# One encoder layer on eight cores: earlier copy of the attention sums, earlier reuse of the rotary key banks

**Profile.** How to read it: one execution, slowest core, us unless ns; L and a number is a source line. 1 busy time by engine, 2 the same in 40 slices (tenths; PEclk the granted TensorE clock), 3 DMA queues, 4 the chain that set the end, 5 groups by cost and what they waited for, 6 DMA issues and landing times.

```text
span 2008.8 us, 33127 instructions; the slowest of 8 cores (2003.6 to 2008.8 us)
## 1 busy us (share of the span) xinstructions
PE 1897.4 (94%) x12002; PEld 1094.7 (54%) x12002; DVE 1000.0 (50%) x1388; ACT 753.3 (37%) x1070; POOL 187.2 (9%) x281
## 2 busy tenths in 40 slices
PE   4999989998889999999999999999999999999996
PEld 1444445554445555556666644666654566644565
DVE  3654221334664544554666631466631366643677
ACT  4622101107877777766222200122210122233565
POOL 5610000000000000001000000000000000001000
PEclk9999999999999999999999999999999999999998
DMA  9762234362004435557444444444444464444613
GB/s 224 223 131 43 44 64 80 55 121 55 29 2 87 82 75 85 88 96 130 74 74 75 76 74 82 75 77 80 73 72 77 82 107 74 68 75 82 114 44 126
DMA packets 64862, 170.57 MB, mean 85 GB/s; under 512 B 11200, under 2 KB 25792, under 8 KB 64576
## 3 DMA queue, kind: packets, MB, share of 16 engines
q0 software_dynamic: 34992, 125.58, 37.8%
q1 hardware_dynamic: 29456, 42.60, 6.9%
q10 hardware_dynamic: 256, 0.26, 0.0%
HBM read 279.29 MB, written 8.39 MB: 143 GB/s over the span
## 4 chain that ended last, share of the span: by engine, by line
PE 82%; DVE 6%; ACT 4%; issue 3%; DMA 2%; SPq 2%; DVEq 0%; POOL 0%; ACTq 0%; POOLq 0%
PE ps L375 82%; ACT big L805 4%; DVE big L1082 3%; DVE big L1094 2%; DMA big<-xo 1%; SPq L1672 1%; DMA big<-big 1%; SPq L1711 1%; DVE big L1085 0%; POOL big L1624 0%; DVE big L1091 0%; ACTq L946 0%; ACT L805 0%; ACTq L944 0%; SPq L1663 0%
## 5 line engine op out<-in xcount | busy, mean ns | idle before, releaser
L375 PE MATMUL ps<-big 128*128 128x342 bf16 (+5 forms) x12002 | 1897.4, 325 | 99.4 <-DVE big L1082 44.7
L375 PEld LDWEIGHTS ps<-big 128*128 128x128 bf16 (+1 forms) x12002 | 1094.7, 98 | 901.4 <-issue 191.4
L805 ACT ACTIVATE big<-big 128x1024 f32<-128x1024 f32 (+9 forms) x574 | 428.1, 765 | 873.7 <-DVE big L1082 682.5
L1082 DVE TENSOR_TENSOR big<-big 128x342 bf16<-128x342 f32 (+8 forms) x470 | 307.6, 676 | 158.6 <-ACT big L805 125.3
L1085 DVE SCALAR_TENSOR_TENSOR big<-big 128x1024 f32<-128x1024 f32 (+1 forms) x228 | 258.3, 1133 | 214.2 <-ACT big L805 204.6
L805 ACT ACTIVATE big<-ps 128x684 bf16<-128x684 f32 (+1 forms) x432 | 293.9, 710 | 170.6 <-PE ps L375 142.9
L1082 DVE TENSOR_TENSOR big<-ps,big 128x1026 f32<-128x1026 f32 (+7 forms) x271 | 214.3, 808 | 253.6 <-PE ps L375 230.5
L1082 DVE TENSOR_TENSOR big<-big,ps 128x342 f32<-128x342 f32 (+1 forms) x96 | 82.8, 865 | 246.2 <-PE ps L375 244.3
L1615 POOL DMA_DIRECT2D big<-wup x88 | 46.5, 528 | 544.1 <-PE ps L375 509.9
L805 ACT ACTIVATE big<-ps,big 128x512 bf16<-128x512 f32 x50 | 34.2, 686 | 139.0 <-PE ps L375 139.0
L1615 POOL DMA_DIRECT2D big<-wo x48 | 25.4, 529 | 478.2 <-PE ps L375 459.3
(11 more groups left out here) (25 smaller groups left out, 54.6 us busy)
## 6 DMA issues: line engine op xcount, KB each, us to landing
big<-wup POOLq DMA_DIRECT2D x88, 512.0 KB, 5.1
big<-wo POOLq DMA_DIRECT2D x48, 512.0 KB, 6.0
big<-wdn POOLq DMA_DIRECT2D x32, 480.0 KB, 4.9
big<-xa SPq DMA_DIRECT2D x24, 512.0 KB, 4.2
big<-xo SPq DMA_DIRECT2D x16, 512.0 KB, 11.0
big<-wg POOLq DMA_DIRECT2D x16, 512.0 KB, 12.9
big<-wdn POOLq DMA_DIRECT2D x16, 448.0 KB, 4.8
y<-big SPq DMA_DIRECT2D x32, 192.0 KB, 1.9
```

Of the source, the lines that this page charges most:

```text
L375: return pe.matmul(out, lhsT=lhsT, rhs=rhs, start=start, stop=stop)
L805: return ac.activation(out=out, in_=in_, func=func, **kw)
L1082: return ve.tensor_tensor(out=out, in0=a, in1=b, op=op)
```

**Starting point.**

| what | value |
|---|---|
| time, median of 3 runs (lowest to highest) | 2010.71 us (2009.47 to 2011.61) |
| profiled execution: its time, span of its slowest core | 2010.31 us, 2008.8 us |
| spans of the eight cores | 2003.6 to 2008.8 us |
| TensorE busy | 1897.4 us, 94% of the span |
| VectorE, ScalarE busy | 1000.0 us, 753.3 us |
| chain that ended last | TensorE 82%, VectorE 6%, ScalarE 4% |
| attention, 466 to 895 us: TensorE waits for VectorE products (line 1082) | 19.1 us, 25 times |
| the same stretch: TensorE waits for VectorE copies (line 1094) | 4.9 us, 17 times |
| the same stretch: TensorE waits for ScalarE (line 805) | 15.3 us, 34 times |
| the same stretch: ScalarE waits for TensorE | 82.0 us, 139 times |

**Reference program.**

```python
a = rms_norm(h, g_mix); z = a @ w_in             # q, k, v, gu, gv
q = apply_partial_rope(q, cos, sin)
k = apply_partial_rope(k, cos, sin)              # r1*c - r2*s, r2*c + r1*s
pr = softmax(q @ k.T * scale)                    # two score maps per head
o = (pr[0] - lam * pr[1]) @ v                    # 8 heads of 128
attn_out = rms_norm(o, g_subln) * (1 - lambda_init)
gmlp_out = spatial_gating(gu, gv, ...)
h = h + concat(attn_out, gmlp_out) @ w_out
h = h + conv_glu_ffn(rms_norm(h, g_ffn), ...)
h = h + (p @ w_ple_up) * sigmoid(rms_norm(h, g_ple) @ w_ple_gate)
return rms_norm(h, g_final)
```

**Patch.** The rotary key rows: TensorE reuses a bank pair after the last of the four products that read it (`cos`), where it waited for the sum that is formed from them (`rope ... 1`). The end of a unit: the copy of banks 4 and 5 waits for the last weighted matmul (`o`), where it waited for the 16 matmuls of the softmax sums behind it; the wait for the sums and for the previous unit's `row` matmul stands ahead of the split.

```diff
                     if blk == 3:
-                        pe.wait_ge(*d_x.at(("rope", 0, 1)))
+                        pe.wait_ge(*d_x.at(("cos", 0)))
                     elif b < 4:
...
                     if t >= 2:
                         pe.wait_ge(*d_g.at(("u", t - 2)))
                     else:
-                        pe.wait_ge(*d_x.at(("rope", 3 - t, 1)))
+                        pe.wait_ge(*d_x.at(("cos", 3 - t)))
                     own_tile((16, 24)[half] + t % 4, t, "u")
...
             def take_sums(u):
+                ve.wait_ge(*pe_o.at(("o", 16 * u + 15)))
+                if u:
+                    ve.wait_ge(*d_n.at(("sq3", u - 1)))
+                copy(XO, ps[:, 4:6, 0:NB]).then_inc(*d_n.mark(("xo", u)))
                 ve.wait_ge(*pe_o.at(("sum", 2 * u + 1)))
                 if u:
-                    ve.wait_ge(*d_n.at(("sq3", u - 1)))
                     ve.wait_ge(*pe_o.at(("row", u - 1, 1)))
-                copy(XO, ps[:, 4:6, 0:NB]).then_inc(*d_n.mark(("xo", u)))
                 split3(ps[:, 6, 0:NB], 0, ("s3", u))
```

**Outcome.** The edit saved 1.5% of the run time.

The kernel takes 1980.7 us (median of four runs) against 2010.18 us for the kernel before, measured beside it. One of the four took 2018.4 us in a slower state, with granted clocks of 0.975 to 0.992 on the cores of one die against 0.994 to 0.995 on the other, so all comparisons here use fast runs alone. They give 1980.3 us, 29.9 us less; the ratio is 0.9851, with a 95% interval from 0.9831 to 0.9870. The profiled execution took 1980.26 us, and its cores spanned 1972.0 to 1978.6 us.

The account below looks back on a forecast made before the run. The prediction took TensorE (94% busy) to bound the kernel. Its terms, 9 us at the key stall and 14.5 us in attention, made 23.5 us: 2010.7 - 23.5 = 1987 us, range 1980 to 1996 us.

Parts of the forecast that it names:

- Both mechanisms: TensorE stands still for VectorE once behind the last rotary key tile (9 us) and 24 times in attention (14.5 us).
- The key stall: Behind the last rotary key tile: first gating tile starts 7.0 us sooner, higher clock gives 2.0 us more; about 9 us.
- the attention term: At 24 splits of the softmax sums: split starts roughly 0.7 us sooner, at most 17 us, taken as 14 to 15.
- The discount: In attention: some gain turns into waits for exponentials, so at most 17 us was taken as 14 to 15 us.
- The rival: ScalarE's exponentials pace attention units, and earlier gating tiles meet weight loads held up by key moves; 2010 us; same: 0.03.

**Why the prediction was right, and what it mis-sized.**

It forecast 1987 us, with a range from 1980 to 1996 us; 1980.7 us was measured, at the low edge. Both mechanisms were right, one term was too small, and some 2.5 us of the gain came from two places that it had no term for.

**The main cause is the order of VectorE's queue at the end of an attention unit.** There VectorE copies two PSUM banks away and splits the softmax sums into three parts that TensorE needs next. The copy of banks 4 and 5 needs only the weighted matmuls, but it waited for the 16 sum matmuls behind them, and the split of the sums stood behind the copy. With the copy moved ahead alone, the kernel took 1991.6 us against 2012.2 us, 20.6 us of the 29.9 us by which the medians with and without the whole change differ (1980.3 and 2010.2 us). That it is the split's start that counts, and not the earlier release of the banks, was shown from both sides. With the banks freed early but the split held back by two extra copies, the whole gain was gone (ratio 1.0004, attention 416 us). With the split early but the banks freed later than they had been, attention took 399 us, against 415 us before and 397 us with both early.

The Trainium skill, page "PSUM — Partial Sum Buffer", section "Engine vs sequencer instructions", describes VectorE's queue as strictly first in, first out. The traces agree: the split started 0.79 us behind the start of the copy before and after, so with the copy starting 0.77 us sooner the split came 0.78 us sooner (medians of 24 units).

**The key stall was right.** The prediction said that the last sum of the rotary key rows waits for a DMA move to free its small buffer, that the banks are free 7 us earlier, and that a short stall leaves the clock up: 9 us in all. The stall of TensorE behind the last rotary key tile and the gating tile that follows it took 17.5 us before and 8.9 us after on the mean of the cores, 8.6 us less, and with only this wait changed the kernel took 8.7 us less. On the profiled cores the idle time fell from 8.43 to 1.65 us, and the granted clock of the tile behind it rose from 0.79 to 1.00. That nothing took the gain back later, because the late sum is wanted only by attention, held as well: attention was unchanged at 415 us in that kernel.

**The term that was too small is the attention term.** The prediction took 0.7 us a unit at most, from a copy that is hidden behind the sum matmuls and a wait of about 0.2 us that remains, and then cut 17 us to 14.5 us because "some of the gain will turn into waits for exponentials". Measured were 18.4 us over 23 units, 0.8 us each, about as much as the split moved (0.78 us), and about 0.7 us in the first unit. The waits did not disappear: at 22 of 24 splits TensorE still stands, mostly for 0.31 us. Since it stood there before and after, it gained what the split gained. The discount did not come: TensorE's waits for ScalarE rose by 0.9 us only, from 15.3 to 16.2 us. ScalarE was itself often idle for TensorE, and that idle time fell from 80.0 to 69.8 us. Both engines were held by the same stop, so making it shorter moved both.

**About 2.5 us of the gain came from the granted clock in two other places.** The prediction had no term for it. It is counted here on the mean of the cores, which fell by 30.6 us. The first place lies between the first gating tile and attention, where TensorE stands until VectorE, itself waiting for the DMA moves of the query pieces, releases it. The stall did not change (3.0 us on the mean before, 3.1 us after), but the tile behind it took 8.7 to 10.1 us on all eight cores before and 7.3 us on five of eight after: 1.0 us on the mean. The second place is in the last stage: behind the same stall of 2.02 us, the following matmuls took 59.7 to 59.9 us on all eight cores before and 58.2 us on seven of eight after: 1.5 us on the mean. In the other kernels, which run the same program at both places, the cores with the short time were, at the first and the second place, one and two of eight with the key wait alone, none and six with the copy alone, none and five with the split held back, one and one with the banks freed late, none and three with the key wait behind the difference. So the short time came most often in kernels with an early copy, but also where that copy gained nothing in attention, and seldom in one where it did. What decides it stays open, and by these traces 1.3 us of the 20.6 us of the copy alone are of this kind. A further 0.3 us is a stall near the end that took 5.0 us in the three kernels with the late copy and 4.7 us in those where copy and split are early; no run shows why.

**The rival** (the exponentials set the pace, and the earlier gating tiles run into late weight loads) did not happen: the tiles ran on without a wait (22.25 us of matmuls from the first tile on), and attention became shorter by 18.4 us.

**What to carry to other kernels.**

Look at the queue order of the engine that releases a stop: work that needs only an early input should not wait for a late one, above all when the operation that really is on the path stands behind it. Release a buffer after its last reader, not after the next result, and check whether that result waits for something slow such as a DMA move. While an engine still stands at a stop, it gains as much as the work that releases it comes earlier; here 0.31 us a unit is still left to gain at the split. Before discounting a gain for the next engine, see whether that engine is idle at the same stop; it was here, and the gain stayed.

**What the runs showed of the hardware that was not expected.**

Whether the clock falls behind a stall of two microseconds was different from core to core in one and the same run. A granted clock of 1.00 is the upper of TensorE's two levels, 2.4 GHz; a mean below it says that part of the stretch ran at the lower one, 1.2 GHz. With a stall of 1.65 us at the key banks, the tile behind it took the short time on all 16 cores of two kernels. With 2.25 us it was slow on three of eight cores. The windows of a slow and a fast core of that kernel (first gating tile; the clock is the third number from the end):

```profile
262.50:271.60 9.10, 9.04 (x51) 5.60 (x52) 0.81 (x2) 0.00 (x0) 0.00 (x0) 0.81 0.36 71
```

```profile
261.70:269.10 7.40, 7.32 (x51) 4.91 (x52) 0.76 (x2) 0.00 (x0) 0.00 (x0) 1.00 0.45 83
```

The same work took 1.7 us longer where the mean granted clock was 0.81. The stretch behind the 2.02 us stall of the last stage shows it too, first on a core of the kernel before, then on a core of the kernel after:

```profile
1859.30:1864.00 4.70, 4.70 (x14) 2.57 (x15) 2.07 (x4) 2.88 (x5) 1.29 (x3) 0.64 1.03 169
```

```profile
1827.60:1832.30 4.70, 4.68 (x24) 2.90 (x25) 1.96 (x4) 2.85 (x5) 1.31 (x3) 1.00 1.05 171
```

At 0.64 TensorE got through 14 matmuls in 4.7 us, at 1.00 through 24. So a stall of that length can cost 1.7 us more than its own idle time, on some cores and not on others. Its length alone does not decide: ahead of attention the tile behind a stall of 2.04 us took 9.0 us on one core of the kernel before, and the tile behind a stall of 3.76 us took 7.3 us on one core of the kernel after. A change of a microsecond or two must be compared over all cores before it is put down to the edit.
